# Trunk step: the attention loop regrouped, forget sums as row products, and 19 convolution rounds shared between VectorE and ScalarE

### What does this kernel compute?

```python
def forgetting_attention_prompt(q, k, v, logf):      # 16 heads x 64
    c = jnp.cumsum(logf, axis=1)
    ...
        s = jnp.einsum('bqhd,bkhd->bhqk', q_blk, k) * scale
        bias = c_blk^T[..., None] - c_keys[:, :, None, :]
        p = softmax(where(k_pos <= q_pos, s + bias, -inf))
        return jnp.einsum('bhqk,bkhd->bqhd', p, v)
def forgetting_attention_sample(...):                 # 8 samples, k/v = cache pages + new row
    ...
    return jnp.einsum('bhqk,bkhd->bqhd', p, v_all)
def conv_branch(u, prev, conv_w, conv_b, g, b):       # 1024 channels, 31 taps
    y, new_prev = causal_depthwise_conv(u, prev, conv_w, conv_b)
    return silu(layer_norm(y, g, b)), new_prev
# mix = (sigmoid(g_attn) * att @ w_attn_proj + sigmoid(g_conv) * conv @ w_conv_proj) @ w_out
# then LayerNorm, routed experts (top 4 of 32), LayerNorm
```

### What was edited?

The sample loop works by groups of four samples (one buffer from each of four samples a step, all four buffers waited for first and released at the step's end), with one masking and one turning for each group. The scores of pair i+1 are issued ahead of the value products of step i. The forget sums are made once, as rows of 16 heads, and one product with 16 rows adds them to a score. VectorE does three convolution rounds in each step; the eight that are left stand between the gates of the attention projection, and the mean and variance sums move behind them. In 19 rounds ScalarE multiplies the late tap of three tiles and VectorE adds the three at once. ScalarE loads logf_row earlier.

```diff
 # SyncE
-            for r in range(4):
-                load_pages(vpages, 0, r, 4 + r, K_USES)
+            def load_values(i):
+                for a in range(4):
+                    load_pages(vpages, 2 * a + i // 4, i % 4, 4 + 4 * (i % 2) + a, i // 2 + (0 if i % 2 else K_USES))
+            load_values(0)
...
-            for s in range(2, NS):
-                for r in range(4):
-                    load_pages(vpages, s, r, 4 + 4 * (s % 2) + r, s // 2 + (0 if s % 2 else K_USES))
-                if s < 6:
-                    load_w(proj_w[0][:, :, 256 * (s - 2):256 * (s - 1)], SEC, s - 2)
+            load_values(1)
+            for i in range(2, NS):
+                load_values(i)
+                if i < 6:
+                    load_w(proj_w[0][:, :, 256 * (i - 2):256 * (i - 1)], SEC, i - 2)
 # TensorE
+            pe.wait_ge(sem["logf_done"], 1)
+            for base in (0, 64):
+                out = pb[6][base:base + H, 0:2 * P]
+                mm(out[:, 0:P], logf[:, 0, :], tri[:, :], start=True, stop=False)
+                mm(out[:, P:2 * P], logf[:, 0, :], onesm, start=False, stop=False)
+                last = mm(out[:, P:2 * P], logf[:, 1, :], tri[:, :], start=False, stop=True)
+            last.then_inc(sem["forget_sums"], 1)
             section(SEC - 1, range(0, 2))
...
+            def values(i, odd):
+                group, slots = i // 4, 4 + 4 * (i % 2)
...
+                if not odd:
+                    for a in range(4):
+                        pe.wait_ge(full[slots + a], 32 * (i // 2 + 1) + (0 if i % 2 else 32 * K_USES))
+                g = 2 * (i % 4) + odd
+                for half in range(2):
+                    for a in range(4):
+                        v = ring[:, slots + a, odd * D + half * 512:odd * D + (half + 1) * 512]
+                        last = mm(pb[5 + half][32 * a:32 * a + 32, :], S_smp[:, g, 32 * a:32 * a + 32], v,
+                                  start=g == 0, stop=False)
+                        if odd and half:
+                            last.then_inc(free[slots + a], 1)
...
-                    mm(s0, qT[r, i, 0:P], kT[r, i, 0:P], start=True, stop=False)
-                    mm(s0, decay[par][:, hh, 0, :], after, start=False, stop=True)
-                    mm(s1, qT[r, i, P:2 * P], kT[r, i, 0:SEQ], start=True, stop=False)
-                    mm(s1[:, 0:P], decay[par][:, hh, 1, :], after, start=False, stop=False)
-                    mm(s1, decay[par][:, hh, 2, :], ones_after[:, :], start=False, stop=True)\
+                    mm(pb[hh][:, 0:3 * P], ident[c, column:column + 1].to_broadcast([H, P]), c_rows[c, :],
+                       start=True, stop=False)
+                    mm(pb[hh][:, 0:P], qT[r, i, 0:P], kT[r, i, 0:P], start=False, stop=False)
+                    mm(pb[hh][:, P:3 * P], qT[r, i, P:2 * P], kT[r, i, 0:SEQ], start=False, stop=True)\
                         .then_inc(sem["scores_mm"], 1)
...
             for i in range(NS):
-                head_pair(i)
+                if i + 1 < NS:
+                    scores(i + 1)
+                values(i, 0)
+                turn_probs(i)
+                if i == 4:
+                    turn_own_heads(0)
+                values(i, 1)
+                prompt_values(i)
...
+            project(attT, SEC, sem["gated"], 0, range(0, 5))
             pe.wait_ge(sem["conv_done"], 3)
             for k in range(KT):
                 last = mm(pb[6][:, 0:TOK], onesm, y_conv[:, k, :], start=(k == 0), stop=(k == KT - 1))
...
-            project(attT, SEC, sem["gated"], 0, range(0, 2))
-            pe.wait_ge(sem["squares"], 1)
+            project(attT, SEC, sem["gated"], 0, range(5, 7))
+            pe.wait_ge(sem["norm_helped"], 1)
             for k in range(KT):
                 last = mm(pb[7][:, 0:TOK], onesm, squares[:, k, :], start=(k == 0), stop=(k == KT - 1))
...
-            project(attT, SEC, sem["gated"], 0, range(2, 8))
+            project(attT, SEC, sem["gated"], 0, range(7, 8))
 # ScalarE
+            def products(n):
+                if n >= 2:
+                    act.wait_ge(sem["taps_added"], n - 1)
+                tile, d = ASSISTED[n]
+                width = SEQ - LATE - d
+                for a in range(3):
+                    w_l = (tile + a) * W + (W - 1) - LATE - d
+                    last = copy(tap_rows[n % 2][:, a, 0:width], u_val[:, tile + a, 0:width],
+                                cw_cols[:, w_l:w_l + 1])
+                last.then_inc(sem["tap_products"], 1)
 # VectorE
+                    if (tile, d) in ASSISTED:
+                        n = ASSISTED.index((tile, d))
+                        dve.wait_ge(sem["tap_products"], n + 1)
+                        late = late_all[:, :, d:SEQ - LATE]
+                        tt(late, late, tap_rows[n % 2][:, :, 0:SEQ - LATE - d], ALU.add).then_inc(sem["taps_added"], 1)
...
+            for i in range(NS):
                 dve.wait_ge(sem["exps"], i * 2 + 2)
+                v.reciprocal(psums[i % 2], psums[i % 2]).then_inc(sem["recips"], 1)
+                if i + 1 < NS:
+                    statistics(i + 1)
+                for done in range(LOOP_ROUNDS * i, LOOP_ROUNDS * (i + 1)):
+                    late_round(done)
...
             dve.wait_ge(sem["gates"], 1)
...
+            rest = list(range(LOOP_ROUNDS * NS, 32))
+            for n in rest[0:1]:
+                late_round(n)
+            for m in range(5):
+                attention_gate(range(m, m + 1))
+                for n in rest[1 + (len(rest) - 1) * m // 5:1 + (len(rest) - 1) * (m + 1) // 5]:
+                    late_round(n)
+            dve.wait_ge(sem["moments_mm"], 1)
+            stt(y_conv, pb[6][:, 0:TOK].unsqueeze(1).to_broadcast([P, KT, TOK]), -1.0 / D, y_conv,
+                ALU.mult, ALU.add).then_inc(sem["norm_steps"], 1)
+            attention_gate(range(5, 7))
```

More of the change, by code:

```diff
@@ L26 @@
 q_stored qb_free kv_turned kv_copied kv_stored prodP_full prodP_free scores_done self_done
-after_sums bias_mm max_part max_turned max_diag max_spread shifted sample_exps sum_part sum_spread
+after_sums bias_mm sample_exps
 u_sig conv_done uout_turned uout_copied conv_stored prompt_read scores_mm row_stats
 exps probs_done turned_mm probsT_copied oT_copied v_mm att_done v_padded
-pair_staged smp_out own_masked own_turned mean_mm centred squares var_mm var_done
-std_done normed conv_act gates gated router_parts router_bias router_ready out_mm raw_done y1_done y1_turned logits_read row_var row_std
+forget_sums forget_rows scores_read recips tap_products taps_added smp_out own_masked own_turned
+conv_act gates gated router_parts router_bias router_ready out_mm raw_done y1_done y1_turned logits_read row_var row_std
 yT_copied router_mm logits_max exps_r mask_done rank_mm weights_done wT_turned wT_copied bdown_mm
@@ L118, in trunk_step @@
         small = sb("small", [P, 448])
-        own_mask = sb("own_mask", [P, 2, H // 2])
-        half_rows = sb("half_rows", [P, 2])
+        own_mask = sb("own_mask", [P, 2, H])
+        quarter_rows = sb("quarter_rows", [P, 4])
         def sec(s):
@@ L145, in trunk_step @@
         conv_part, logit_sb = la_cols[:, 0:512], la_cols[:, 512:512 + TOK]
-        decay = [a.rearrange("p (h a c) -> p h a c", h=2, c=P) for a in (asc[:, 768:1536], la_cols[:, 0:768])]
-        probs = asc[:, 1536:2304].rearrange("p (h c) -> p h c", h=2)
+        c_rows = asc[:, 0:3 * P]
+        probs = [a.rearrange("p (h c) -> p h c", h=2) for a in (asc[:, 1536:2304], asc[:, 768:1536])]
         probsT = asc[:, 2304:3072].rearrange("p (h c) -> p h c", h=2)
         attT = xT
-        own_heads = proj[:, 2 * CH:2 * CH + 512]
+        own_heads = proj[:, 2 * CH:2 * CH + D]
         LATE = (W + 1) // 2
+        cw_cols = cw[:, :, :].rearrange("p k w -> p (k w)")
+        ASSISTED = [(2, d) for d in range(3, 15)] + [(5, d) for d in range(1, 8)]
+        tap_rows = [a[:, 0:3 * SEQ].rearrange("p (a n) -> p a n", n=SEQ) for a in (lf_cols, la_cols)]
+        late_all = proj[:, 2 * CH + D:2 * CH + D + 3 * SEQ].rearrange("p (a n) -> p a n", n=SEQ)
         late_sums = [proj[:, 2 * CH + D + a * SEQ:2 * CH + D + a * SEQ + SEQ - LATE] for a in range(3)]
@@ L203, in trunk_step @@
         self_s = small[0:NS, 144:160]
-        nmax = small[:, 160:164].rearrange("p (h a) -> p h a", h=2)
-        psums = small[:, 164:168].rearrange("p (h a) -> p h a", h=2)
+        nmax = [small[:, 160 + 4 * i:164 + 4 * i].rearrange("p (h a) -> p h a", h=2) for i in range(2)]
+        psums = [small[:, 384 + 4 * i:388 + 4 * i].rearrange("p (h a) -> p h a", h=2) for i in range(2)]
         smax = small[:, 168:169]
@@ L232, in trunk_step @@
         K_USES, V_USES = NS, NS // 2
+        LOOP_ROUNDS = 3
         PLACES = 12
@@ L461, in _ @@
                 first, second, third, fourth = (
-                    ident[:, 32 * a + 16 * par + 8 * (a % 2):32 * a + 16 * par + 8 * (a % 2) + 8] for a in range(4))
+                    ident[:, 32 * a + 16 * par:32 * a + 16 * par + 16] for a in range(4))
```

(155 more changed lines are left out.)

74 lines of the change are left out of this document (27 added, 47 removed).

### What did one profiled run look like?

One profiled execution on the slowest core, in us unless ns is written; L12 is line 12 of the kernel. 1 busy time (PEld: TensorE's weight loads), 2 busy tenths in 40 slices (PEclk: granted clock), 3 DMA queues, 4 the chain that ended last, 5 costly groups with the idle time before them and its releaser, 6 DMA issues.

```text
span 1512.0 us, 22420 instructions
## 1 busy us (share of the span) xinstructions
PE 1428.7 (94%) x6955; PEld 673.7 (45%) x6956; DVE 623.7 (41%) x1389; ACT 297.5 (20%) x746; POOL 189.2 (13%) x205
## 2 busy tenths in 40 slices
PE   8988899899999999999999999999999999999996
PEld 6766686344774333333333333333333333333333
DVE  0498868998324332232322323233232232323224
ACT  1202012444301312111211211121121121112111
POOL 1345530000000000100100010000010011001000
PEclk9999999999999899999999999999999999999998
DMA  9799986892941899999999999899999999999853
GB/s 273 234 358 373 379 288 268 318 371 96 355 161 49 326 364 418 417 418 417 418 417 417 418 417 418 321 351 418 418 418 418 417 417 417 416 418 417 349 212 140
DMA packets 148146, 526.80 MB, mean 348 GB/s; under 512 B 21317, under 2 KB 62846, under 8 KB 115323
## 3 DMA queue, kind: packets, MB, share of 16 engines
q1 hardware_dynamic: 112302, 389.69, 66.2%
q0 software_dynamic: 34816, 134.23, 22.4%
q10 hardware_dynamic: 989, 2.40, 0.4%
HBM read 522.83 MB, written 4.40 MB: 349 GB/s over the span
## 4 chain that ended last, share of the span: by engine, by line
PE 44%; DMA 40%; DVE 6%; SPq 3%; DVEq 3%; issue 2%; ACT 1%; POOL 0%; POOLq 0%; ACTq 0%
DMA ring<-in_w_down 23%; DMA ring<-in_w_gate_up 15%; PE pb L878 14%; PE pb L541 9%; PE pb L898 8%; PE pb L827 2%; DVEq L1338 2%; PE pb L861 2%; PE pb L634 1%; DVEq L1304 1%; DVE proj L1395 1%; PE pb L733 1%; PE pb L886 1%; DVE proj L1401 1%; SPq L266 1%
## 5 line engine op out<-in xcount | busy, mean ns | idle before, releaser
L878 PE MATMUL pb<-ring,v_nat 128*64 128x512 f32 x2176 | 512.5, 602 | 12.8 <-DMA ring<-in_w_gate_up 11.4
L878 PEld LDWEIGHTS pb<-ring,v_nat 128*64 128x64 f32 x2176 | 144.1, 137 | 279.8 <-issue 257.2
L898 PE MATMUL pb<-ring,proj 128*64 128x512 f32 x1088 | 250.4, 597 | 12.1 <-DMA ring<-in_w_down 11.3
L541 PE MATMUL pb<-xT,ring 128*128 128x264 f32 x1024 | 238.2, 395 | 17.1 <-DMA ring<-in_w_in 16.3
L541 PEld LDWEIGHTS pb<-xT,ring 128*128 128x128 f32 x1024 | 198.0, 194 | 55.9 <-issue 17.0
L494 POOL DMA_DIRECT2D ring<-in_w_down x128 | 91.5, 715 | 1015.6 <-PE pb L898 860.2
L1055 ACT COPY v_nat<-pb 128x512 f32<-128x512 f32 (+1 forms) x108 | 62.9, 585 | 645.2 <-PE pb L827 340.0
L898 PEld LDWEIGHTS pb<-ring,proj 128*64 128x64 f32 x1088 | 73.4, 136 | 158.3 <-issue 129.9
L1690 DVE TENSOR_TENSOR xT<-xT,pb 128x264 f32<-128x264 f32 x256 | 92.5, 423 | 92.8 <-PE pb L861 92.8
L1647 DVE COPY v_nat<-pb 128x512 f32<-128x512 f32 x34 | 23.5, 691 | 194.4 <-PE pb L878 194.4
L457 POOL TENSOR_TENSOR ring<-ring 128x1024 f32<-128x1024 f32 x32 | 87.0, 2725 | 88.6 <-DMA ring<-in_cache_k 41.8
(11 more groups left out here) (304 smaller groups left out, 996.2 us busy)
## 6 DMA issues: line engine op xcount, KB each, us to landing
ring<-in_w_gate_up SPq DMA_DIRECT2D x256, 1024.0 KB, 16.7
ring<-in_w_down POOLq DMA_DIRECT2D x128, 1024.0 KB, 16.3
ring<-in_cache_k SPq DMA_DIRECT2D x64, 512.0 KB, 6.9
ring<-in_cache_v SPq DMA_DIRECT2D x64, 512.0 KB, 6.1
ring<-in_w_in SPq DMA_DIRECT2D x28, 1024.0 KB, 9.7
ring<-q_scratch SPq DMA_DIRECT2D x8, 512.0 KB, 9.3
ring<-in_w_attn_proj SPq DMA_DIRECT2D x4, 1024.0 KB, 9.3
ring<-in_w_out SPq DMA_DIRECT2D x4, 1024.0 KB, 12.2
```

Of the source, the lines that this page charges most:

```text
L541: last = mm(pb[m % 2][:, 0:TOK], w[:, k, (m % 2) * P:(m % 2 + 1) * P], src[:, k, :], start=(k == 0), stop=(k == KT - 1))
L878: last = mm(pb[b][half * CAP:(half + 1) * CAP, :], lhs, ring[:, place, c0:c0 + 512], start=c == 0, stop=c == KT - 1)
L898: last = mm(pb[b][half * CAP:(half + 1) * CAP, :], act_buf[:, 2 * k + t, :], ring[:, place + k, c0:c0 + 512], start=k == 0 and t == 0, sto ...
```

### How long did it take before?

| what | value |
| --- | --- |
| median time | 1507.15 us |
| profiled execution: its own time, its span | 1513.61 us, 1512.0 us |
| TensorE / VectorE / ScalarE busy | 1428.7 / 623.7 / 297.5 us |
| mean granted clock of TensorE | 0.982 |
| attention loop: first score product, last value product done | 260.07 us, 372.6 us |
| last V page issued | 344.6 us |
| gates' sigmoid done on ScalarE | 382.35 us |
| convolution projection starts | 415.60 us |
| cached V, w_attn_proj | 64 pages of 512 KB, 4 chunks of 1024 KB |

### Faster or slower?

The kernel now needs 1.2% more time.

The changed kernel takes 1525.51 us (median of 4 runs, 1524.06 to 1527.95) against 1506.88 us of the kernel before (4 runs): ratio 1.0119, 95% interval 1.01 to 1.0138, so 1.2% slower. The profiled execution took 1527.95 us, its span is 1526.4 us.

The account below looks back on a forecast made before the run. Engines bound the old loop, V's stream the changed one: its end 12.5 us earlier at 360 us, plus 55 us behind it for 43, leaves the projection at 415 us; 1509 us predicted, 8 times in 10 between 1500 and 1517.

Parts of the forecast that it names:

- the balance: Whole kernel: a loop ending 12.5 us earlier is given back behind it, so the convolution projection starts at 415 us as now.
- the engines set the pace of the loop before and not V's stream: Attention loop before the change: TensorE and VectorE about nine tenths busy set its pace, DMA at 394 GB/s close behind.
- V's stream becomes the floor: Changed loop: engines alone would shrink it by 20 us or more, but 29.4 MB at 394 GB/s take 75 us.
- the loop would end 12.5 us earlier, at 360 us: Attention loop's end: buffers free at about 276 us, 75 us of stream, about 8 us of last products.
- the first release of V's buffers: Loop's step 0: its buffers come free together at its end, at about 276 us, since VectorE still does early rounds.
- rounds and gates behind the loop give the gain back: Loop's end to convolution projection: 55 us instead of 43, with eight rounds VectorE had done before.
- loop's end to the sigmoid's end: Behind the loop: the gates' sigmoid is done 10 us after the loop.
- rounds and gates: Behind the sigmoid: VectorE's eight rounds and the gates follow, about 21 us.
- mean sum: Behind rounds and gates: the mean takes 3.7 us.
- two tiles of projection, variance sum: Behind the mean: two tiles of projection take 7.1 us, then the variance 3.7 us.
- variance's end to Silu's end: Last term ahead of the convolution projection: 9.3 us.
- such a pause and its clock: Ahead of the mean: TensorE idles longer, and a lower granted clock behind it may add a few microseconds.

### Why was the prediction wrong?

The prediction of 1509 us, with a range of 1500 to 1517, missed the measured 1525.51 us. The step that failed is the balance: an attention loop that ends 12.5 us earlier was to pay for 12 us more behind it, so that the convolution projection starts at 415 us as before. It started at 429.6 us, for the loop gained only 3 to 4 us by the traces, and the stretch behind it lost 18 us.

The main cause of the slowdown is the work that the change put behind the attention loop: eight convolution rounds on VectorE, and behind them the mean and variance sums over the channels, which need them. From the loop's end to the convolution projection it takes 61.3 us instead of 43.0. Before, TensorE's own work made up most of that stretch, and ScalarE's Silu was done 15 us ahead of the projection; in the changed kernel the projection waits for Silu. With the rounds put back into the loop the kernel took 1514.00 us (ratio to the kernel before 1.005), with the sums put back as well 1507.45 us (ratio 1.0, 0.9985 to 1.0014).

Point by point:

- That the engines set the pace of the loop before and not V's stream: supported. With half of each V page left out from the third step on, the kernel before took 0.9994 of its time (0.9982 to 1.0007), and its steps at the full clock kept their length (13.2 us for the fourth step, with and without).
- That V's stream becomes the floor once the engines are relieved: right. The changed kernel with the same half left out has a loop of 95.0 us instead of 108.2 and takes 1513.55 us, 12 us less.
- That the loop would end 12.5 us earlier, at 360 us: wrong in size. It ended at 368.3 us, 4 us earlier in these two traces, and the kernel before ranges from 111.0 to 112.5 us for its loop. Of the 8 us too much, 5 are the first release of V's buffers, 280.9 us for the 276 I estimated, and 4 the stream, 78.8 us for 75 (the last step's products took 8.6 us for 8, and the predicted sum of 359 us was rounded up by 1). The release is late for two reasons in step 0: TensorE waited 2.7 us for VectorE at 265 us, ahead of the second pair's scores, and it worked at a lower granted clock, 0.50 from 262 to 272 us, so that the score products behind the wait took 6.3 us for 3.4 in the next step and the first 16 value products 3.64 us for 1.92. The clock had fallen before that wait. The kernel before issued the first of these pages at 269.7 us, the changed one at 281.7 us: a stream that starts 12 us later is what the regrouped loop then waits for. An earlier release was not tried.
- That rounds and gates behind the loop give the gain back: right in mechanism, and too small. The terms, in us:

| term | predicted | measured |
| --- | --- | --- |
| loop's end to the sigmoid's end | 10 | 11.3 |
| rounds and gates | 21 | 23.4 |
| mean sum | 3.7 | 6.5 |
| two tiles of projection, variance sum | 10.8 | 10.7 |
| variance's end to Silu's end | 9.3 | 9.3 |
| sum | 55 | 61.2 |

The projection starts 0.1 us behind Silu's end, at 61.3 us.

- The mean sum is the largest miss. TensorE idled 6.25 us ahead of it, and it ran at a granted clock of 0.59 (402 to 410 us), 6.54 us for 3.72. With the rounds back in the loop no pause stood ahead of it, and it took 3.72 us. The prediction named such a pause and its clock but put no time for them into the sum of 55 us.
- The eight rounds with the gates between them took 23.4 us for 21; three waits of VectorE for the attention projection's tiles, 2.3 us in all, make up about that difference.
- ScalarE's share of the first two terms was not foreseen. The last tap product of the loop waited for ScalarE's copy of the last heads, VectorE waited 4.7 us for that product, and ScalarE's copies of the convolution state then waited for VectorE's add. With ScalarE's tap products left out the sigmoid came 1.5 us sooner.

The two sizes that failed, 8 us in the loop and 6 us behind it, lie on the same side: 1509 + 8.3 + 6.3 is 1523.6 us. Both contain time at a lower granted clock, 0.50 in the loop's first step and 0.59 at the mean sum, for which the sums had no term.

Why so little came from the sharing: a round in which ScalarE multiplies the late taps and VectorE adds three tiles at once took VectorE 2.17 us for 2.40. The Trainium skill, on the page VectorE: DVE Perf Modes (section "The TRN2 errata — SBUF-src ops pay a fixed extra latency per instruction"), gives an fp32 add of two tensors N elements and 151 cycles at 0.96 GHz. By that an add of 714 elements lasts 0.90 us, and the trace agrees with 0.90 us; the three instructions of a third of that length that it replaced followed each other every 0.38 us, 1.1 us in all.

How much the loop itself gained stays open between nothing and 4 us: by the traces 3 to 4 us, by the kernel with rounds and sums put back (1.0, 0.9985 to 1.0014) at most 2.3 us. The loop before is no fixed length either: three steps at a lower granted clock made 112.5 us in one execution, two made 111.0 us in another, and with half of V left out, where no step fell, it took 108.0 us.

### What carries over to other kernels?

Work that is taken out of a loop to relieve an engine isn't free where it lands: ask what waits for its last piece there, and count every step from that piece to the next stage, with a term for the pause and the clock behind it (here 6.54 us for 3.72). Before relieving two engines in a loop, divide the bytes that the loop streams by the rate of a full DMA stretch and start from the first release of a buffer: here 29.4 MB from 281 us took until 360 us, and the loop kept 106.4 to 108.3 us with three or four rounds in a step and with or without ScalarE's help. A regrouping that releases the buffers later starts that stream later. Handing an engine's work to another pays only by what the first engine no longer spends: three multiplies moved, and 0.23 us of 2.40 saved.

### What did the runs show of the hardware?

The granted clock fell where TensorE's records show no pause. In the changed kernel with half of each V page left out from the third step on it went from 1.00 to 0.59 within one step (287.3 to 294.1 us, no idle time) and to 0.60 in the next, behind score products whose weights fill 16 or 64 rows of the array. One later step of that run, and one step of the changed kernel that had no wait, kept the full clock behind the same products. In the kernel before, where products with 128 rows of weights stand between them, the same part of a step kept 1.00:

```profile
289.40:294.00 4.60, 4.60 (x22) 2.81 (x20) 4.26 (x12) 2.21 (x8) 0.00 (x0) 1.00 1.03 409
294.00:297.90 3.90, 3.90 (x33) 1.54 (x32) 3.59 (x11) 1.89 (x8) 0.00 (x0) 1.00 1.05 375
```

In the kernel before, the same wait of 0.86 us for ScalarE was followed by a lower clock in one execution and not in another (the products behind the wait in the third step, first in the kernel before, then in that kernel with half of V left out):

```profile
298.82 1.59 PE L670 MATMUL pb<-ident,asc 128*128 128x128 f32 x6 [0.86 <-ACT asc L1056]
300.35 1.94 PE L634 MATMUL pb<-ring,S_smp 128*32 128x512 f32 x8
...
297.11 1.24 PE L670 MATMUL pb<-ident,asc 128*128 128x128 f32 x6 [0.86 <-ACT asc L1056]
298.28 1.07 PE L634 MATMUL pb<-ring,S_smp 128*32 128x512 f32 x8
```

Over the whole loop the clock was 0.79 in the changed kernel and 0.92 and 0.94 in the two traces of the kernel before. The levels are 1.2 and 2.4 GHz, and 0.59 or 0.79 are means over stretches of both. The Trainium skill, on the page TensorE: Matmul & The Clock Gate (section "HAM oscillation — how this bites in real kernels"), tells of a clock that falls when TensorE waits for DMA between groups of products; the trace of the changed kernel agrees at its first wait for V (2.25 us of idle, then the 16 products in 3.54 us at 0.52). But such a wait is not needed: without one the same products took 2.91 to 3.08 us in three steps of the changed kernel with half of V left out. What brings the clock down there was not tried.
